# Moving waits and modulation steps, and regrouping attention outputs, in a two-layer hybrid decoder step

**Profiler page.** The page is one execution under the profiler, slowest core; times in us unless marked ns, Lnnn a source line. Parts: engine busy times, 40 slices in busy tenths (PEclk is TensorE's granted clock), DMA queues, the critical chain, the costliest instruction groups (busy, mean ns, idle before and its releaser), DMA issues.

```text
span 1381.3 us, 25516 instructions
## 1 busy us (share of the span) xinstructions
PE 1326.7 (96%) x10266; PEld 1222.0 (88%) x10266; DVE 739.5 (54%) x1460; ACT 574.1 (42%) x863; POOL 82.7 (6%) x161
## 2 busy tenths in 40 slices
PE   6899999999999999999899799989999999999997
PEld 3678898888889898989799699989999999999996
DVE  2435477555677878757444753435444445444441
ACT  4333335455645566555223634323333333333331
POOL 4000003000010011100000000000000000000011
PEclk9999999999999999999999999999999999999998
DMA  8999797454567666767788174636656444544551
GB/s 272 352 357 318 237 351 234 140 168 165 187 190 242 214 220 206 255 204 251 240 311 284 57 238 142 208 113 201 187 163 205 143 147 134 166 146 145 169 164 33
DMA packets 198644, 281.80 MB, mean 204 GB/s; under 512 B 9690, under 2 KB 161731, under 8 KB 197907
## 3 DMA queue, kind: packets, MB, share of 16 engines
q1 hardware_dynamic: 192514, 258.58, 57.1%
q0 software_dynamic: 5744, 21.51, 4.7%
q10 hardware_dynamic: 282, 0.23, 0.1%
HBM read 269.66 MB, written 12.47 MB: 204 GB/s over the span
## 4 chain that ended last, share of the span: by engine, by line
PE 92%; DVE 3%; ACT 2%; issue 1%; DMA 1%; ACTq 0%; POOL 0%; DVEq 0%; POOLq 0%
PE pproj L654 16%; PE pproj L655 15%; PE pproj L656 15%; PE pproj L672 7%; PE pproj L674 7%; PE pproj L673 7%; PE bank L629 6%; PE pproj L721 3%; PE pproj L723 2%; PE pproj L722 2%; PE pproj L764 1%; PE bank L921 1%; DVE hl L1667 1%; DMA acts<-in_state_conv 1%; PE bank L976 1%
## 5 line engine op out<-in xcount | busy, mean ns | idle before, releaser
L654 PE MATMUL pproj<-hh,wh 128*128 128x320 f32 x1216 | 378.5, 311 | 5.6 <-DVE hl L1667 5.6
L655 PE MATMUL pproj<-hl,wh 128*128 128x320 f32 x1216 | 376.6, 310 | 0.0
L656 PE MATMUL pproj<-hh,wl 128*128 128x320 f32 x1216 | 376.5, 310 | 0.0
L1566 DVE TENSOR_TENSOR wl<-raw,wh 128x1024 fp32r<-128x1024 f32 x180 | 219.6, 1225 | 290.0 <-ACT wh L1133 288.2
L1133 ACT ACTIVATE wh<-raw 128x1024 fp32r<-128x1024 f32 x180 | 190.3, 1058 | 358.0 <-PE pproj L656 352.6
L654 PEld LDWEIGHTS pproj<-hh,wh 128*128 128x128 f32 x1216 | 229.0, 188 | 12.2 <-issue 8.8
L656 PEld LDWEIGHTS pproj<-hh,wl 128*128 128x128 f32 x1216 | 229.1, 188 | 0.0
L655 PEld LDWEIGHTS pproj<-hl,wh 128*128 128x128 f32 x1216 | 229.0, 188 | 0.0
L1152 ACT ACTIVATE wh<-raw 128x1024 fp32r<-128x1024 f32 x116 | 122.0, 1056 | 210.5 <-PE pproj L674 136.6
L672 PE MATMUL pproj<-hh,wh 128*128 128x320 f32 x640 | 206.2, 322 | 0.0
L674 PE MATMUL pproj<-hh,wl 128*128 128x320 f32 x640 | 198.1, 310 | 0.0
(11 more groups left out here) (333 smaller groups left out, 1603.4 us busy)
## 6 DMA issues: line engine op xcount, KB each, us to landing
adaw<-in_ada_w SPq DMA_DIRECT2D x152, 512.0 KB, 6.9
raw<-in_odd_w_in SPq DMA_DIRECT2D x128, 512.0 KB, 3.9
raw<-in_even_w_in SPq DMA_DIRECT2D x104, 512.0 KB, 5.3
ada<-in_ada_w SPq DMA_DIRECT2D x32, 512.0 KB, 9.4
raw<-in_even_w_out SPq DMA_DIRECT2D x32, 512.0 KB, 6.0
raw<-in_odd_w_out SPq DMA_DIRECT2D x32, 512.0 KB, 3.6
s<-in_state_hgrn POOLq DMA_DIRECT2D x8, 512.0 KB, 6.0
out_sh_s<-s POOLq DMA_DIRECT2D x8, 512.0 KB, 4.4
```

The lines of the kernel that those rows point to most:

```text
L654: mm(out, wh[:, q, k, cs], oph[:, kk, :], start=(kk == 0), stop=False)
L655: mm(out, wh[:, q, k, cs], opl[:, kk, :], start=False, stop=False)
L656: last = mm(out, wl[:, q, k, cs], oph[:, kk, :], start=False, stop=(kk == KC - 1))
L1566: tt(wl[:, q], raw[:, q], wh[:, q].bitcast(F32), ALU.subtract).then_inc(lo_ready, 1)
```

**Starting point.**

- Median of 3 runs: 1379.97 us (1379.87 to 1381.90)
- The profiled execution's own time: 1382.95 us
- Its span, first to last instruction: 1381.3 us
- Mean granted TensorE clock: 0.984
- Busy: PE, weight loads, DVE, ACT, POOL: 96%, 88%, 54%, 42%, 6%
- Memory traffic: 204 GB/s over the span

**Computes.**

```python
cond = silu(c)
mod = cond @ ada_w[layer] + ada_b[layer]          # shift, scale, gate
h = rms_norm(x, norm_w[layer]) * (1 + scale) + shift
out = even_mixer(h, ...) if layer == 0 else odd_mixer(h, ...)
x = x + gate * out
```

**Patch.** It has these parts. `ada_accumulate` no longer waits for `mod_done` where G is above U_OUT0 + 6 = 32 (so at G = 36, 40 and 44). At the start, chunks 0 to 3 are issued between the transposes of pairs j = 4 to 7, the wait for `cond_done` moves ahead of the transposes, and `ada_first(1)` is issued ahead of `norm_sum(0)`. In the early quarters the modulation moves from step n + 1 to the end of step n: ACT's `modulate` behind its split, DVE's `mod_first` and `first_tiles` behind its split, and `low_part` to step n + 1 ahead of the split. A sample job's outputs become four matmuls over the cached rows of 64 columns each and then two over the new rows with 128 columns each. A prompt head's outputs are issued with those of the next head, matmul by matmul in the two column tiles, in the odd head's step; `prompt_out` copies both at once, and `probs_out` waits for the pair before.

```diff
--- before.py
+++ after.py
@@ -677,7 +677,8 @@
         def ada_accumulate(G, landed=None):
             if G % 4 == 0:
                 pe.wait_ge(ada_out, G // 4)
-                pe.wait_ge(mod_done, G // 4)
+                if G <= U_OUT0 + 6:
+                    pe.wait_ge(mod_done, G // 4)
             for s in range(4):
                 pe.wait_ge(s_aq[s], 16 * (G - 7) if landed is None else 16 * landed)
                 piece(4 * G + s, adaw[:, s])
@@ -754,6 +755,7 @@
             last = tr(bank[3][:, 16 * c:16 * c + 16], scnat[:, 0, c * P:c * P + P], ident[0:16, 0:16])
         last.then_inc(s_tp, 1)
         pe.wait_ge(s_xin, 48)
+        pe.wait_ge(cond_done, 1)
         for j in range(KC // 2):
             if j >= 2:
                 pe.wait_ge(xc_act, 2 * j - 2)
@@ -763,11 +765,12 @@
                     r = P if t < 2 else NS
                     last = tr(pproj[:, 2 * (j % 2) + e, t * P:t * P + r], xnat[0:r, t, c * P:c * P + P], ident[0:r, 0:r])
             last.then_inc(s_xt, 1)
-        pe.wait_ge(cond_done, 1)
-        ada_first(0)
+            if j >= 4:
+                ada_chunk(j - 4)
+        ada_first(1)
         pe.wait_ge(consts, 2)
         norm_sum(0)
-        for G in range(1, 4):
+        for G in range(2, 4):
             ada_first(G)
         pe.wait_ge(vecs_done, 1)
         ada_select(0)
@@ -864,7 +867,7 @@
                     last = tr(ps[0:NS, 256 + e * P:256 + e * P + P], pj[:, 192 * e + WIN:192 * e + 192], ident[:])
             last.then_inc(j_pt, 1)
 
-        def outputs(j):
+        def sample_outputs(j):
 
             pe.wait_ge(j_ptsb, j + 1)
             if j == 0:
@@ -872,22 +875,29 @@
             else:
                 pe.wait_ge(j_g, j)
             pt, ps = pt2[:, j % 2, :], bank[3]
-            if j >= 4:
-                hd = j - 4
-                rows, vs = slice(64 * (hd % 2), 64 * (hd % 2) + 64), slice(64 * (hd // 4), 64 * (hd // 4) + 64)
-                mm(ps[rows, 0:128], vnat[:, 0, vs], pt[:, 0:128], start=True, stop=True)
-                mm(ps[rows, 128:256], vnat[:, 0, vs], pt[:, 128:256], start=True, stop=False)
-                last = mm(ps[rows, 128:256], vnat[:, 1, vs], pt[:, 256:384], start=False, stop=True)
-            else:
-                for e in range(2):
-                    b = 2 * j + e
-
-                    for kc in range(2):
-                        vs, c = slice(P * kc, P * kc + P), P * e + 64 * kc
-                        mm(ps[:, c:c + 64], vc[:, b, vs], pt[:, c:c + 64], start=True, stop=False)
-                        last = mm(ps[:, c:c + 64], vnat[0:NS, 2, vs], pt[0:NS, 256 + c:256 + c + 64],
-                                  start=False, stop=True)
+            for e in range(2):
+                for kc in range(2):
+                    c = P * e + 64 * kc
+                    mm(ps[:, c:c + 64], vc[:, 2 * j + e, P * kc:P * kc + P], pt[:, c:c + 64], start=(c == 0), stop=False,
+                       skip_group_check=True)
+            for kc in range(2):
+                out = ps[:, 0:256].rearrange("p (e k q) -> p e k q", e=2, k=2)[:, :, kc, :]
+                new = pt[0:NS, 256:512].rearrange("p (e k q) -> p e k q", e=2, k=2)[:, :, kc, :]
+                last = mm(out, vnat[0:NS, 2, P * kc:P * kc + P], new, start=False, stop=(kc == 1), skip_group_check=True)
             last.then_inc(j_o, 1)
+
+        def pair_outputs(j):
+
+            pe.wait_ge(j_ptsb, j + 2)
+            pe.wait_ge(j_g, j)
+            vs = slice(64 * ((j - 4) // 4), 64 * ((j - 4) // 4) + 64)
+            halves = [(slice(64 * m, 64 * m + 64), pt2[:, m, :]) for m in range(2)]
+            for rows, pt in halves:
+                mm(bank[3][rows, 0:128], vnat[:, 0, vs], pt[:, 0:128], start=True, stop=True)
+            for rows, pt in halves:
+                mm(bank[3][rows, 128:256], vnat[:, 0, vs], pt[:, 128:256], start=True, stop=False)
+            for rows, pt in halves:
+                mm(bank[3][rows, 128:256], vnat[:, 1, vs], pt[:, 256:384], start=False, stop=True).then_inc(j_o, 1)
 
         def v_rows(h):
 
@@ -1014,8 +1024,10 @@
                 kv_rows(n - 29)
             if 32 <= n < 36:
                 cached_keys(n - 32)
-            if 0 <= n - J0 - 3 < NJOB:
-                outputs(n - J0 - 3)
+            if 0 <= n - J0 - 3 < NB // 2:
+                sample_outputs(n - J0 - 3)
+            if NB // 2 <= n - J0 - 3 < NJOB and (n - J0 - 3) % 2:
+                pair_outputs(n - J0 - 4)
             if 0 <= n - J0 - 2 < NJOB:
                 probs_t(n - J0 - 2)
             if 0 <= n - J0 < NJOB:
@@ -1263,8 +1275,10 @@
         def probs_out(j):
 
             act.wait_ge(j_pt, j + 1)
-            if j >= 2:
-                act.wait_ge(j_o, j - 1)
+            if j >= 6:
+                act.wait_ge(j_o, j - j % 2)
+            elif j >= 2:
+                act.wait_ge(j_o, min(j - 1, 4))
             pt, ps = pt2[:, j % 2, :], bank[2]
             if j >= 4:
                 A(pt[:, 0:384], ps[:, 0:384], ACT.Copy).then_inc(j_ptsb, 1)
@@ -1275,9 +1289,7 @@
         def prompt_out(j):
 
             act.wait_ge(j_o, j + 1)
-            hd = j - 4
-            rows = slice(64 * (hd % 2), 64 * (hd % 2) + 64)
-            A(acts[rows, C_Q + hd // 2, 0:SEQ], bank[3][rows, 0:SEQ], ACT.Copy).then_inc(j_g, 1)
+            A(acts[:, C_Q + (j - 4) // 2, 0:SEQ], bank[3][:, 0:SEQ], ACT.Copy).then_inc(j_g, 2)
 
         def forget_gates(n):
 
@@ -1414,7 +1426,7 @@
                 scaled(n - J0 - 2)
             if 0 <= n - J0 - 1 < NJOB:
                 exps(n - J0 - 1)
-            if 4 <= n - J0 - 4 < NJOB:
+            if 4 <= n - J0 - 4 < NJOB and (n - J0 - 4) % 2:
                 prompt_out(n - J0 - 4)
             h, r = head_step(n)
             if r == 0 and 0 <= h < HH:
@@ -1451,10 +1463,10 @@
             if n < NE - NA:
                 if jn == ADA_END[sg]:
                     ada_evac(sg)
-                if jn == ADA_END[sg] + 1:
-                    for j in range(2):
-                        modulate(0, 2 * sg + j, j)
             split_early(n + 3)
+            if n < NE - NA and jn == ADA_END[sg]:
+                for j in range(2):
+                    modulate(0, 2 * sg + j, j)
             side(n)
         for n in range(N0, N1):
             split_early(n + 3)
@@ -2068,12 +2080,12 @@
                     for j in range(2):
                         first_normed(2 * sg + j)
                 if jn == ADA_END[sg] + 1:
-                    mod_first(sg)
-                    first_tiles(sg)
+                    for j in range(2):
+                        low_part(0, 2 * sg + j, j)
             split_early(n + 3)
-            if n < NE - NA and jn == ADA_END[sg] + 1:
-                for j in range(2):
-                    low_part(0, 2 * sg + j, j)
+            if n < NE - NA and jn == ADA_END[sg]:
+                mod_first(sg)
+                first_tiles(sg)
         for n in range(N0, N1):
             if n == N0:
                 add_partial(NE - 1)
```

**Forecast.** TensorE, busy for 96% of the span, was taken as the bound. Terms 12.6 + 10.6 + 5.0 + 6.8 + 0.5 + 2.0 = 37.5 us, taken from the median 1379.97, gave 1342.5 us, range 1335 to 1352.

**After the run.** Change in run time: -2.7%.

The changed kernel takes **1343.64 us** (median of 4 runs, 1341.9 to 1344.91) against 1380.93 (4 runs, 1379.87 to 1383.33) beside it: a ratio of 0.9727, 95% interval 0.9708 to 0.9745. The forecast was 1342.5 in a range of 1335 to 1352, so the time, the sign and the order of size were right. The profiled execution took 1343.21 around a span of 1341.6, 39.7 less than the span of the earlier trace rows. That is more than the medians differ by (37.3), because the profiled execution of before was one of its longer ones; the experiments show what of it that was.

The account below looks back on a forecast made before the run.

Parts of the forecast that it names:

- The wait for `mod_done`, 12.6: TensorE behind the spreadings at fourth output unit and G = 44: idle time and low clock go, 6.1 + 6.5 us.
- Modulation, 10.6: Early quarters, three cases: TensorE's waits and low clock behind two of them go, 3.7, 1.4 and 5.5 us.
- Sample outputs, 5.0: Sample jobs' output blocks on TensorE: 2.80 us becomes 1.6, changes of arrangement 8 to 2, for 4 jobs.
- Low clock in the job steps, 2.0: Two half-clock stretches behind sample outputs, near 254 and 282 us: one or both go; bounds -1.5 and 3.5 us.
- Pairs, 6.8: Prompt outputs: two column tiles run together, 8 blocks of 0.83 us instead of 16 of 0.81; bounds 0 and 7.1.
- The rival in which the tiles don't overlap: Prompt output pairs: column tiles don't run together, 6.8 us is lost, 1349.5 us; chance 7%.
- the bound "0 (issued one behind the other)": Prompt output pairs, lower bound of the gain: nothing gained if the matmuls are issued one behind the other.
- The start, 0.5: First group: complete at 44.9 us instead of 45.2, norm level with it; bounds 1.5 lost and 5 gained.
- The rival of an early clock: Start: chunks between the transposes raise the clock, the start gives 5 us, total 1338; chance 12%.
- DMA-bound early quarters: Rival for early quarters: gain returns as waits for chunks, half of 10.6 us lost, 1348; chance 8%.
- Slower by late splits of ScalarE: Rival: ScalarE, queued at the pair wait in `probs_out`, splits late, PE waits in 8 pairs; 1384 us; chance 1%.
- The bound of 1336: Whole kernel: low end of the forecast's own bounds, 1336 to 1350 us, with all high ends but the clock.

Follow-up runs that it names:

- e1: Kernel before with only the mod_done wait taken away at G = 36, 40 and 44: 1367.51 us, ratio 0.9916.
- e2: Kernel before with only the early modulation moved one step earlier on ScalarE and VectorE: 1371.34 us, ratio 0.9940.
- e3: Kernel before with only the start changed, four chunks between the transposes and norm_sum(0) behind the second four: 1379.08 us, ratio 0.9997.
- e5: Kernel before with only the prompt outputs issued in pairs, sample outputs still alternating: 1374.48 us, ratio 0.9955.
- e6: Changed kernel with a pair's six matmuls issued one head after the other instead of alternating between column tiles: 1344.91 us, ratio 0.9738.
- e9: Changed kernel with the old alternating sample outputs put back, all else as changed: 1350.95 us, ratio 0.9785.

**Why the prediction was right, step by step.**

- **The wait for `mod_done`, 12.6.** Measured 12.65 alone. In the profile after, 6.16 at the fourth output unit and about 6.5 at the second place. Both halves of the reasoning held: the idle time, and the clock behind it.
- **Modulation, 10.6.** By the two profiles, the chunks and the quarter behind them took 4.00 + 5.21 in the first case and take 1.43 + 3.72, 4.1 less; the chunks of the second took 2.90 and take 1.43, 1.5 less; the 132 records of the third took 25.19 and take 20.02, 5.2 less: 10.7. The term is right for the execution it was read from and too large for the median one: alone it measured 8.8. What failed is that the low clock of that one execution, 2.7 us in the third case and 1.2 in the first, was taken as always there. Four other profiles with the old order had the third stretch 1.1 us shorter (three) or 2.7 shorter (one), and two of them had none in the first case; the mean of all five is 8.8. The 0.65 us that DMA takes back ahead of quarter 27 was not in the sum.
- **Sample outputs, 5.0.** 4.9 in the blocks. **Low clock in the job steps, 2.0.** Mis-sized on the low side: the two drops of the earlier trace rows cost 3.1 in the profile, and no new one came. In four other profiles with the old sample outputs (e1, e2, e3, e5) such drops cost 3.1, 3.1, 1.5 and 1.5, 2.5 on average over the five. Together 7.0 was forecast; 4.9 + 2.5 = 7.4 comes out of these rows, 7.55 was measured alone and 7.3 when taken back out of the kernel after. The reasoning on the blocks had one premise wrong: it says that only the changes go, but four of 16 records go too. Its own prices (0.11 a record, 0.2 a change) would make the old block 3.4 us instead of the 2.80 it takes, so a change was priced too high; the new block came out at 1.57 against 1.6 because it holds only two of them.
- **Pairs, 6.8.** 7.5 in the blocks and even steps of the profile, 5.6 (4.1 to 8.1) by the medians. The even step gained 0.13 where 0.09 was taken. The rival in which the tiles don't overlap fell twice, by the 0.81 of a pair and by e6, where they overlap even when issued one behind the other. The rival's price was wrong too: the bound "0 (issued one behind the other)" is refuted by e6's 1.07: that order still saves 5.3 us in the profile, 0.67 a pair.
- **The start, 0.5.** The group and the norm finish level, at 44.8, where 44.9 was forecast; the gain was nearer 1.2 (32.23 to 31.07 behind the first transpose), because the waits for chunks were 2.1 and the mixing added only 0.1 a chunk, where 0.3 a change had been taken. VectorE's first tiles came 3.1 us later behind the first transpose, where 3.8 had been taken. The rival of an early clock fell. By the length of its records the clock rose at 38.6 us, later than the 36.2 of before; the chunks between the transposes ran at 1.0 us for 8 records, the lower level. Four chunks among the transposes did not raise it, and no run tried more.
- **DMA-bound early quarters.** Fell in the form in which it was put: the DMA share is as high as before around 94 us and no projection waits for a chunk. About 0.65 us of it is real, by way of ScalarE's split ahead of quarter 27.
- **Slower by late splits of ScalarE.** Fell: no wait in front of a projection stands in the steps of the pairs.

The parts measured alone add up to 12.65 + 8.8 + 1.1 + 7.55 + 5.6 = 35.7, the whole to 37.3. With the 7.5 that the profiles show for the pairs it would be 37.6. Each of the medians is uncertain by 2 or more, so nothing speaks of parts that work on one another. Of the offset of 3.0 between the profiled execution and the median, 1.1 is the longer low clock of the third case, which the modulation term took in full. That the sum (37.5 against 37.3) came out to 0.2 is in part luck: modulation was 1.8 too large, and sample outputs with their clock (0.5), start (0.6) and pairs (0.7 by the profiles) together about 1.8 too small. The forecast time was 1.1 too low mainly because the kernel before, measured beside the result, took 1380.93 and not 1379.97. The bound of 1336, all high ends but the clock, comes out as 1337 or 1340, by which of the two clock terms is left out; nothing rests on it.

**What to carry to other kernels.**

Where one engine is busy for 96%, a short idle time in front of it costs its own length and often a stretch of low clock behind it (0 to 2.7 us here behind one and the same wait of 2.8); price the two together, but take the second from several executions, since it varies where the first does not. Count the matmul records and the changes of arrangement of small matmuls, and group those of one kind: six changes and four records fewer were worth 1.2 us a job, with the columns unchanged. And before moving an auxiliary step (a norm, gates with their table loads), write down what then stands behind it on its engine: the forget gates were moved to two other places, and part or all of the wait came back at the next consumer.

**What had not been expected.**

- Two column tiles overlap even when one tile's six records are all issued before the other's: the second starts two records (0.27 us) after the first, and the block takes 1.07 us against 0.81 in alternating order.
- Behind one and the same wait of 2.8 us the low clock lasted 6.8, 3.4 or 0 us in five profiles of kernels that are the same up to there but for the start. And with the old sample outputs the low stretches in their steps lay at 269 and 280 us in one profile (e1), at 243 and 270 in another (e2), each 3.4 us long, and lasted 6.8 in e9. What decides it was not found.
- At the start, taking the norm early cost 2.4 us in its one profile although it ended 1.2 us earlier. TensorE stood 1.0 us in front of it, and more of the 64 records behind it ran at the lower clock; that the idle time is the reason was not tried apart from the new order.
